# Merging the instruction streams of mixer stages within and across token blocks, with two pools of PSUM banks

## The edit

Each stage becomes a generator that takes one block number, with a `yield` between its instructions. `merge` hands out one step of each generator in turn. Two pairs of stages are merged: the B loop with the C front of the same block, and the C state loop with the norm and mixer A of the next block. In a merged pair one stage takes PSUM banks 0 to 3 and the other 4 to 7; elsewhere the ring of 8 stays. Mixer A's output has tiles of its own, one for even and one for odd blocks; the Silu of B's gate is taken in B preparation and kept in bf16; the ring of weight buffers has 6 in place of 7.

```diff
-    bctr = [0]
-
-    def nps():
-        b = banks[bctr[0] % 8]
-        bctr[0] += 1
-        return b
+    bctr = {None: 0, 0: 0, 1: 0}
+
+    def nps(pool=None):
+        i = bctr[pool]
+        bctr[pool] += 1
+        if pool is None:
+            return banks[i % 8]
+        return banks[pool * 4 + i % 4]
...
-    def interleave(gens):
+    def merge(gens):
         gens = list(gens)
         while gens:
             for g in list(gens):
                 try:
                     next(g)
+                    yield
                 except StopIteration:
                     gens.remove(g)
...
-    NWB = 7
+    NWB = 6
...
+    YTAs = [Tl(f"YTA{i}", [128, 2, TB], BF16, nd=2) for i in range(2)]
+    SLs = [Tl(f"SL{i}", [128, TB], BF16) for i in range(3)]
...
+        def gen_normA(tb):
+            PB = 1
             t0 = tb * TB
-            norm_block(t0, TB, lambda j: ADA.t[:, j:j + 1], lambda j: MOD.t[:, j:j + 1], HBF.t, HBF.D)
+            YTA = YTAs[tb % 2]
+            norm_block(t0, TB, lambda j: ADA.t[:, j:j + 1], lambda j: MOD.t[:, j:j + 1], HBF.t, HBF.D, pool=PB)
+            yield
+            def _gen_mixa(cc):
...
+            yield from merge([_gen_mixa(_i) for _i in range(2)])
+        def gen_Bprep(tb):
...
+                project(13 + hp, Pg.t[:, :TB], [Pg.D], evac="dve")
+                yield
+                act(SLs[hp].t[:], Pg.t[:, :TB], AF.Silu, [Pg.D], [SLs[hp].D])
...
+        def gen_Bloop(tb):
+            PB = 0
+            for c in range(NCH):
...
+                        mm(ab[ps_, 0:32], ka.t[ps_, cs_], qa.t[ps_, ca_], True, True, [ka.D, qa.D], [abd])
+                        yield
+                        mm(ab[ps_, 32:64], KT.t[ps_, cs_], QT.t[ps_, cb_], True, True, [KT.D, QT.D], [abd])
+                        yield
...
+        for tb in range(NTB):
+            if tb == 0:
+                run(gen_normA(0))
+            run(gen_Bprep(tb))
+            run(merge([gen_Bloop(tb), gen_Cfront(tb)]))
+            run(gen_Bepi(tb))
+            run(gen_Cmid(tb))
+            run(merge([gen_Cds(tb)] + ([gen_normA(tb + 1)] if tb + 1 < NTB else [])))
+            run(gen_Cgn(tb))
+            do_wout(tb)
```

More of the change, by code:

```diff
@@ L363, in interleave, with run @@
                     next(g)
+                    yield
                 except StopIteration:
                     gens.remove(g)
+    def run(g):
+        for _ in g:
+            pass
+    def interleave(gens):
+        run(merge(gens))
     CSI = Tl("CSI", [128, 8])
@@ L523, in build_program, with project @@
         wiv = win_d[l].rearrange("(k p) n -> p k n", p=128)
-        def project(chunk, dst_ap, dst_deps, evac="act"):
+        def project(chunk, dst_ap, dst_deps, evac="act", pool=None):
             wb = wchunk(wiv[:, :, chunk * 128:(chunk + 1) * 128])
-            bk, bd = nps()
+            bk, bd = nps(pool)
             for k in range(8):
@@ L538, in build_program @@
         memset("dve", XAH.t[:], 0.0, [XAH.D])
-        for tb in range(NTB):
+        PGs = [PT[6], PT[7], PT[8]]
+        cur = [None] * NCH
+        def gen_normA(tb):
+            PB = 1
             t0 = tb * TB
-            norm_block(t0, TB, lambda j: ADA.t[:, j:j + 1], lambda j: MOD.t[:, j:j + 1], HBF.t, HBF.D)
[L544 to L547, removed]
+            YTA = YTAs[tb % 2]
+            norm_block(t0, TB, lambda j: ADA.t[:, j:j + 1], lambda j: MOD.t[:, j:j + 1], HBF.t, HBF.D, pool=PB)
+            yield
+            def _gen_mixa(cc):
+                S = SSETS[cc]
+                XA, YA = PT[cc], PT[2 + cc]
+                yield
+                project(cc, XA.t[:, 3:3 + TB], [XA.D], pool=PB)
+                yield
+                cp("act", XA.t[:, 0:3], XAH.t[:, cc, :], [XAH.D], [XA.D])
+                yield
+                cp("act", XAH.t[:, cc, :], XA.t[:, TB:TB + 3], [XA.D], [XAH.D])
+                yield
+                project(2 + cc, YA.t[:, :TB], [YA.D], evac="dve", pool=PB)
+                yield
+                u = S[0]
+                yield
+                cw = lambda j: col(f"conv_w{l}", cc * 4 + j)
+                yield
+                ts("dve", u.t[:, :TB], XA.t[:, 0:TB], cw(0), col(f"conv_b{l}", cc), ALU.mult, ALU.add, [XA.D, COLS.D], [u.D])
+                yield
+                for j in range(1, 4):
+                    stt("dve", u.t[:, :TB], XA.t[:, j:j + TB], cw(j), u.t[:, :TB], ALU.mult, ALU.add, [XA.D, COLS.D, u.D], [u.D])
+                rb, rbd = nps(PB)
+                yield
+                mm(rb[:, :TB], RGBD.t[:, cc, :], u.t[:, :TB], True, True, [RGBD.D, u.D], [rbd])
+                yield
+                ib, ibd = nps(PB)
+                yield
+                mm(ib[:, :TB], IGBD.t[:, cc, :], u.t[:, :TB], True, True, [IGBD.D, u.D], [ibd])
+                yield
+                r = S[1]; ig = S[2]
+                yield
+                act(r.t[:, :TB], rb[:, :TB], AF.Sigmoid, [rbd, COLS.D], [r.D], bias=col(f"rg_b{l}", cc))
+                yield
+                act(ig.t[:, :TB], ib[:, :TB], AF.Sigmoid, [ibd, COLS.D], [ig.D], bias=col(f"ig_b{l}", cc))
+                yield
+                a = S[3]
+                yield
+                act(a.t[:, :TB], r.t[:, :TB], AF.Exp, [r.D, DER.D], [a.D], scale=nsp8(cc))
+                yield
+                m = S[4]
+                yield
+                act(m.t[:, :TB], a.t[:, :TB], AF.Square, [a.D], [m.D])
+                yield
+                act(m.t[:, :TB], m.t[:, :TB], AF.Sqrt, [m.D, EPS.D], [m.D], bias=one_c, scale=-1.0)
+                yield
+                if tb == 0:
+                    memset("dve", m.t[:, 0:1], 1.0, [m.D])
+                tt("dve", m.t[:, :TB], m.t[:, :TB], ig.t[:, :TB], ALU.mult, [m.D, ig.D], [m.D])
+                yield
+                tt("dve", m.t[:, :TB], m.t[:, :TB], u.t[:, :TB], ALU.mult, [m.D, u.D], [m.D])
+                yield
+                h = S[5]
+                yield
+                scan(h.t[:, :TB], a.t[:, :TB], m.t[:, :TB], HST.t[:, cc:cc + 1], [a.D, m.D, HST.D], [h.D])
+                yield
+                cp("dve", HST.t[:, cc:cc + 1], h.t[:, TB - 1:TB], [h.D], [HST.D])
+                yield
+                g1 = S[6]
+                yield
+                act(g1.t[:, :TB], YA.t[:, :TB], AF.Square, [YA.D], [g1.D])
+                yield
+                ts("dve", g1.t[:, :TB], g1.t[:, :TB], 0.044715, 1.0, ALU.mult, ALU.add, [g1.D], [g1.D])
+                yield
+                tt("dve", g1.t[:, :TB], g1.t[:, :TB], YA.t[:, :TB], ALU.mult, [g1.D, YA.D], [g1.D])
+                yield
+                act(g1.t[:, :TB], g1.t[:, :TB], AF.Sigmoid, [g1.D], [g1.D], scale=1.5957691216057308)
+                yield
+                tt("dve", g1.t[:, :TB], g1.t[:, :TB], YA.t[:, :TB], ALU.mult, [g1.D, YA.D], [g1.D])
+                yield
+                tt("dve", h.t[:, :TB], h.t[:, :TB], g1.t[:, :TB], ALU.mult, [h.D, g1.D], [h.D])
+                yield
+                sq = S[7]
+                yield
+                act(sq.t[:, :TB], h.t[:, :TB], AF.Square, [h.D], [sq.D])
+                yield
+                sb_, sbd = nps(PB)
+                yield
+                mm(sb_[:, :TB], bones, sq.t[:, :TB], True, True, [CST.D, sq.D], [sbd])
+                yield
+                act(sq.t[:, :TB], sb_[:, :TB], AF.Ln, [sbd, EPS.D], [sq.D], bias=eps6, scale=1.0 / 64)
+                yield
+                act(sq.t[:, :TB], sq.t[:, :TB], AF.Exp, [sq.D], [sq.D], scale=-0.5)
+                yield
+                stt("dve", YTA.t[:, cc, :], h.t[:, :TB], col(f"beta{l}", cc), sq.t[:, :TB], ALU.mult, ALU.mult,
+                    [h.D, sq.D, COLS.D], [YTA.d[cc]])
+                yield
+            yield from merge([_gen_mixa(_i) for _i in range(2)])
@@ new lines, in gen_Bprep, with _gen_bprep @@
+        def gen_Bprep(tb):
+            def _gen_bprep(hp):
+                S = SSETS[hp]
+                Pq, Pf, Pg = PT[hp], PT[3 + hp], PGs[hp]
+                yield
+                qa, ka, QT, KT, PVB, GB = QAs[hp], KAs[hp], QTs[hp], KTs[hp], PVBs[hp], GBs[hp]
+                yield
+                project(4 + hp, Pq.t[:, :TB], [Pq.D])
+                yield
+                project(7 + hp, Pf.t[:, :TB], [Pf.D], evac="dve")
+                yield
+                project(10 + hp, PVB.t[:], [PVB.D])
+                yield
+                project(13 + hp, Pg.t[:, :TB], [Pg.D], evac="dve")
+                yield
+                act(SLs[hp].t[:], Pg.t[:, :TB], AF.Silu, [Pg.D], [SLs[hp].D])
+                yield
+                s1 = S[0]; kg = S[1]; bc = S[2]; dd = S[3]; e1 = S[4]
+                yield
+                act(s1.t[:, :TB], Pf.t[:, :TB], AF.Sigmoid, [Pf.D], [s1.D])
+                yield
+                act(s1.t[:, :TB], s1.t[:, :TB], AF.Identity, [s1.D, DER.D], [s1.D], bias=lbc(hp), scale=omlc(hp))
+                yield
+                act(s1.t[:, :TB], s1.t[:, :TB], AF.Ln, [s1.D], [s1.D])
+                yield
+                act(kg.t[:, :TB], Pf.t[:, :TB], AF.Sigmoid, [Pf.D], [kg.D], scale=-1.0)
```

(261 more changed lines are left out.)

545 lines of the change are left out of this document (117 added, 428 removed).

## The program it belongs to

```python
for l in range(DEPTH):                       # 2 layers
    mod = (cs @ ada_w[l] + ada_b[l])[:, None, :]
    sh1, sc1, g1, sh2, sc2, g2 = jnp.split(mod, 6, axis=-1)
    h = rmsnorm(x, norm1_g[l]) * (1.0 + sc1) + sh1
    p = h @ w_in[l]                          # 1024 -> 3456
    pa_x, pa_y, pb_q, pb_f, pb_v, pb_g, pc = jnp.split(p, offsets, axis=-1)
    ya = rglru_mixer(pa_x, pa_y, ...)        # A: conv, gates, linear scan, 256 wide
    yb = hgrn2_mixer(pb_q, pb_f, pb_v, pb_g, lb_all[l])   # B: state per 64-token chunk, 384 wide
    yc = rwkv7_mixer(pc, ...)                # C: delta rule, state per chunk, 384 wide
    y = jnp.concatenate([ya, yb, yc], axis=-1) * mix_beta[l]
    x = x + g1 * (y @ w_out[l])
    h = rmsnorm(x, norm2_g[l]) * (1.0 + sc2) + sh2
    x = x + g2 * swiglu(h, ffn_w_gate[l], ffn_w_up[l], ffn_w_down[l])
return rmsnorm(x, final_g)
```

## Where the time went without the edit

| | |
|---|---|
| time, median of 2 runs | 4845.01 us (4788.5 to 4901.53) |
| the profiled execution's own time | 4688.31 us |
| its span, slowest core | 4686.5 us (cores: 4654.9 to 4686.5) |
| mean granted TensorE clock | 0.735 |
| PE busy | 3062.9 us, 65% |
| PE weight load busy | 2162.2 us, 46% |
| DVE busy | 1888.3 us, 40% |
| ACT busy | 1745.1 us, 37% |
| POOL busy | 652.7 us, 14% |
| chain that ended last | PE 51%, DVE 14%, ACT 14%, issue 11%, DMA 10% |
| loads of w_in | 432, 256.0 KB each, 8.0 us to landing |

### One profiled run, no edit

How to read it: one execution, slowest core, us unless ns; L and a number is a source line. 1 busy time by engine, 2 the same in 40 slices (tenths; PEclk the granted TensorE clock), 3 DMA queues, 4 the chain that set the end, 5 groups by cost and what they waited for, 6 DMA issues and landing times.

```text
span 4686.5 us, 83352 instructions; the slowest of 8 cores (4654.9 to 4686.5 us)
## 1 busy us (share of the span) xinstructions
PE 3062.9 (65%) x26432; PEld 2162.2 (46%) x26432; DVE 1888.3 (40%) x5425; ACT 1745.1 (37%) x4937; POOL 652.7 (14%) x762
## 2 busy tenths in 40 slices
PE   4856555555565557979878556555565555699796
PEld 4844344444454444444377345444443444444444
DVE  0035446455454563222200545456455464422223
ACT  1034544545445353131100544545445445421312
POOL 1010201101102011212200110201101101022120
PEclk9976665766666668989955676756666667699898
DMA  9442624425326134748674532605326324168574
GB/s 183 121 64 26 61 23 40 44 28 53 37 26 61 11 37 43 75 48 78 72 141 106 53 37 27 61 10 53 37 26 61 35 29 46 17 61 78 50 76 91
DMA packets 853704, 260.97 MB, mean 56 GB/s; under 512 B 743968, under 2 KB 852128, under 8 KB 852256
## 3 DMA queue, kind: packets, MB, share of 16 engines
q0 software_dynamic: 741120, 186.69, 41.4%
q1 hardware_dynamic: 112160, 68.96, 5.3%
HBM read 433.85 MB, written 8.39 MB: 94 GB/s over the span
## 4 chain that ended last, share of the span: by engine, by line
PE 51%; DVE 14%; ACT 14%; issue 11%; DMA 10%; DVEq 1%; ACTq 0%; SPq 0%; POOL 0%; POOLq 0%
PE bank L312 51%; DMA wst<-ada_w 6%; ACT BIG L303 3%; DMA wbf<-w_in 3%; ACT scr L303 3%; DVE scr L295 2%; DVE scr L286 1%; ACT L303 1%; ACT HBF L303 1%; ACT BIG L307 1%; ACT HB L307 1%; DVE BIG L286 1%; DVE BIG L318 1%; DVE SN L290 1%; DVE scr L318 1%
## 5 line engine op out<-in xcount | busy, mean ns | idle before, releaser
L312 PE MATMUL bank<-BIG,wbf 128*128 128x512 bf16 x4224 | 919.9, 381 | 47.9 <-ACT BIG L303 47.9
L113 POOL DMA_DIRECT2D wbf<-w_in x432 | 377.8, 880 | 2904.2 <-PE bank L312 2803.6
L312 PEld LDWEIGHTS bank<-BIG,wbf 128*128 128x128 bf16 x4224 | 414.8, 98 | 552.6 <-issue 59.5
L312 PE MATMUL bank<-HBF,wbf 128*128 128x256 bf16 x3456 | 501.1, 311 | 205.5 <-ACT HBF L303 108.3
L312 PEld LDWEIGHTS bank<-HBF,wbf 128*128 128x128 bf16 x3456 | 377.0, 112 | 338.3 <-issue 251.2
L312 PE MATMUL bank<-CSI,wst 128*128 128x1 f32 x1536 | 336.6, 352 | 148.5 <-DMA wst<-ada_w 148.2
L312 PEld LDWEIGHTS bank<-CSI,wst 128*128 128x128 f32 x1536 | 332.8, 331 | 152.6 <-issue 152.4
L303 ACT ACT_TABLE_LOAD x203 | 260.4, 1283 | 274.2 <-PE bank L312 142.5
L303 ACT ACTIVATE scr<-bank 128x256 f32<-128x256 f32 x352 | 135.3, 384 | 610.1 <-PE bank L312 584.4
L286 DVE TENSOR_TENSOR BIG<-scr,bank 128x256 bf16<-128x256 f32 x352 | 148.3, 421 | 488.1 <-PE bank L312 449.8
L295 DVE SCALAR_TENSOR_TENSOR X<-bank,MOD,X 128x256 f32<-128x256 f32 (+1 forms) x256 | 158.0, 617 | 271.5 <-PE bank L312 271.4
(11 more groups left out here) (171 smaller groups left out, 5891.7 us busy)
## 6 DMA issues: line engine op xcount, KB each, us to landing
wbf<-w_in POOLq DMA_DIRECT2D x432, 256.0 KB, 8.0
wst<-ada_w SPq DMA_DIRECT2D x96, 512.0 KB, 4.4
wbf<-wg POOLq DMA_DIRECT2D x88, 256.0 KB, 5.3
wbf<-wu POOLq DMA_DIRECT2D x88, 256.0 KB, 4.3
wbf<-wd POOLq DMA_DIRECT2D x64, 256.0 KB, 4.9
X<-xT SPq DMA_DIRECT2D x8, 1024.0 KB, 18.3
outT<-scr SPq DMA_DIRECT2D x64, 128.0 KB, 2.0
wbf<-wd POOLq DMA_DIRECT2D x64, 96.0 KB, 2.9
```

The lines of the kernel that those rows point to most:

```text
L113: self.q[eng].append(("op", lambda e: e.dma_start(out=out, in_=in_), key, 16))
L312: P.op("pe", lambda e: e.matmul(out, lhsT, rhs, start=start, stop=stop), reads=R, writes=W)
```

## Forecast, written ahead of the run

Chains of small dependent operations, with no engine full, were taken to bound the mixer. Gains of 112 us (first merge) and 56 us (second) made 168, 4845 to 4677; predicted 4680 us, 4500 to 4850 in 8 of 10 cases.

## Timing with the edit

The edit cost 3.4% of the run time.

The change makes the kernel slower: ratio 1.0337 to the kernel before, 95% interval 1.0322 to 1.0353, about 158 us of 4690. (Medians over all runs, 4859.95 against 4788.10 us, hold some runs in which one die was slower; the ratios, and the single times given further down, leave these out.)

The account below looks back on a forecast made before the run.

Parts of the forecast that it names:

- Chains bound the mixer, engines have room.: Mixer half of a layer: chains of small dependent operations set the time of a 189 us block; no engine is full.
- Mixer A hides 1.45 chunks of the state loop, 7 us.: Second merge: next block's mixer A, 78 steps, runs beside C state loop chunks of 54 steps and 4.7 us.
- The norm was put as even: Second merge: the norm stops the loop as one step, but its tail leaves the place before mixer A; no net change.
- The first merge nets 7 us a block, 112 us.: B loop with C front: 11 us hidden, 4 lost to queueing, over 16 blocks; 57 steps a chunk against 157.
- The ring of six buffers: Second merge: sixth weight buffer and queueing together cost 3 us, leaving 4 us net in 14 merges, 56 us.
- The strongest counter-case, weights on both merges: Each of 16 blocks gains another 8.11 us weight wait, both merges hide nothing: 4975 us; slower by over 2% given 0.12.

## Looking back

### Why the prediction was wrong

Forecast was 4680 us against 4845, a gain of 168 us or 3.4%; the kernel became 158 us or 3.4% slower (4845 us was the median of two runs; the ratio rests on runs of about 4690). The main cause is the second merge, of the inverse and the C state loop with the next block's norm and mixer A: with it alone undone, and eight banks for all of it, the ratio fell from 1.0337 to 1.0186, 71 of 158 us.

- **Chains bound the mixer, engines have room.** Right as an average, wrong for the stage that counted. The merged generator begins with the inverse, in which PE was busy 12.09 of 13.0 us and DVE 11.71.
- **"Mixer A hides 1.45 chunks of the state loop, 7 us."** This step failed by a misreading of the diff. The state loop stands behind some 300 steps of the inverse, and mixer A's 78 are spent in the first 1.3 of its five levels. The loop kept its 20 us (20.1 before, 20.2 after), and 11.4 us of the 13 us inverse ran alone. With the inverse left to run alone and only the state loop merged, 7.5 us were hidden as forecast, and the block still gained only 1.8 us over no merge.
- **The norm was put as even, its tail being paid inside the merge.** Wrong. Its f32 matmuls took 3.6 us behind the output projection, at a granted clock of 1.00 (2.4 GHz), and 5.6 us behind the masked products, where it was 0.66 on average (3.9 and 6.0 us as means of 16 blocks). From the norm's logarithm to mixer A's last write it took 37.8 us unmerged and 40.4 us merged. Norm and mixer A add 39.2 us to a block behind the output projection and 45.1 us when merged, net of what they hide (the way from the transposes to the group norm grows from 41.9 to 87.0 us). That is 5.9 us in 14 blocks, 83 us, near the 71 measured; 1.0 us of it goes with the inverse having four banks in place of eight (11.3 against 10.3 us for its last levels, with nothing beside them).
- **"The first merge nets 7 us a block, 112 us."** The hidden part was oversized and the loss undersized. A chunk of the B loop has 69 steps and not 57 (24 for matmuls, 15 for copies and products, 24 for matmuls, 6 for the state), so the 157 steps of C front are used up beside 2.3 chunks and not 2.75. What was left ran alone for 8.9 us, so 6 us of the 15 us loop were hidden and not 11; and C preparation grew by 5.4 us where 4 were allowed. With the Silu in the same place as before, the stretch from the end of B preparation to the transposes took 64.4 us against 64.0. As the kernel stands the merge does win: with it alone undone the ratio is 1.0404 (1.0358 to 1.0450), some 30 us more.
- **The Silu was in no term of the sum.** It moved with the buffers and now stands first among B preparation's activations, behind the last projection and with its own table load: 5 us a block more there and 2.4 less in the epilogue. Moved back, the kernel ran at 1.0276, 29 us less.
- **The ring of six buffers** was put with queueing at 3 us in 14 blocks. By itself, in the kernel before, going from seven buffers to six cost 2.0 us a block, 33 us in all (two runs against four). The strongest counter-case, weights on both merges, had the right side and a minor cause.

Second merge, Silu and ring are 71 + 29 + 33 = 133 us of loss, and the first merge won some 30 back, which leaves 102 of 158 us. These come from runs in different surroundings that need not add; the other 56 us are not assigned to one edit.

Why merges pay back what they hide is shown in part. Three f32 matmuls of C preparation took 3.85 us in place of 2.90 when 64-row bf16 matmuls of the B loop stood between them, at the same granted clock of 0.5 (1.2 GHz). The Trainium skill, "TensorEngine Tiling (Array Packing)", Key Properties, says that a change of tiling mode drains the engine; the trace agrees as far as the f32 matmuls start 1.29 and 1.34 us apart across such changes and 0.98 and 0.86 us apart without, though here the type changes with the tile, so the runs do not tell the two apart. Handing out the steps of the first merge in threes restored the 2.9 us, shortened C preparation by 2.9 us and left the total where it was (1.0331, 1.0283 to 1.0380).

### What to carry to other kernels

Before merging two stages, print the busy time of every engine in each of their stretches, down to the first instructions of each generator: round-robin spends the shorter side within the first steps of the longer one, so what stands first there decides. Count the steps in the code: here 69 a chunk were taken for 57, and the 296 ahead of the state loop were not counted. Moving a stage into a merge also takes it out from under whatever hid it before. Count what the change must move to make room (an activation ahead of others on an in-order queue, one weight buffer less) as terms of the sum: here they cost about 60 us against 71 for the second merge itself.

### What the runs showed of the hardware

- An f32 matmul of 128x256 on the full array starts 0.98 and 0.86 us after its like at 1.2 GHz (three in 2.90 us), and 1.29 and 1.34 us after it when a single 64-row bf16 matmul stands between (three in 3.85 us). PE's busy time over the kernel, 162 us above that before with the same 26432 matmuls, is 58 us lower with the steps in threes and 66 us lower with the second merge undone; so it is not all due to such spacing.
- The pairs of 64-row f32 matmuls of C preparation ran six in 3.92 us, and six in 7.4 us (964.67 to 972.04) with small matmuls between: 0.7 us a gap, against 0.5 us for those on the full array.

```profile
945.71 3.92 PE L312 MATMUL bank<-BIG,WAUP 64*128 64x256 f32 x12 [4.67 <-ACT BIG L303]
```

- The same eight f32 matmuls of the norm (16 entries) took 3.62 us at a granted clock of 1.00 and 5.61 us in a stretch where it was 0.66.
- One weight buffer of seven was worth 33 us (two runs against four), with the 16 DMA engines busy 0.39 of the time over one block of the kernel before (750 to 940 us).
